# The opening of a two-block transformer kernel: modulation by columns, and the first products begun pair by pair

## The chip, the cores and the metric

The kernel runs on one core of one Trainium2 chip. The time is device microseconds of one execution. Before the change three runs took 2654.38, 2654.57 and 2656.11 us (median 2654.57). Of the engines, PE is TensorE (matmuls and transposes), DVE VectorE, ACT ScalarE, POOL GpSimd, and SP the engine that issues most DMAs.

## The reference

Two transformer blocks run one after the other on 256 tokens (x) of 1024 features in f32, each with two layers. Only the very start of the first one is touched. There a context of 256 tokens is handled with x, and both are scaled and shifted by a modulation that is computed from c (for x) and c_ctx (for the context):

```python
mod = (silu_c @ ada_w[i] + ada_b[i])[:, None, :]
mod_c = silu_cc @ ada_w[i] + ada_b[i]
sh1, sc1, g1, sh2, sc2, g2 = jnp.split(mod, 6, axis=-1)
...
h = x * (1.0 + sc1) + sh1
hc = ctx * (1.0 + sc1c) + sh1c
y, yc = retention_mixer(h, hc, ret_w_in[j], ret_w_o[j], ret_decay[j], ang_row, ang_col, not last)
```

ada_w[i] is 1024 x 6144: six parts of 1024 columns, of which part 0 is the shift and part 1 the scale of the mixer. The retention mixer multiplies h and hc with ret_w_in, 1024 x 6144: for each of four heads 256 query columns, 256 key columns, 512 value columns and 512 gate columns. Queries and keys of x are rotated, scores of a head are weighted with decays, multiplied with the values, normalised, gated, and multiplied with ret_w_o. What comes after (MLP, a second layer with neighbourhood attention, the second block) is not touched.

## The kernel before

Features lie on the 128 partitions in eight tiles (kt 0 to 7), tokens along the free dimension: 512 of them, x and context side by side. For precision every operand is kept as a high and a low part, and each product is three matmuls (`mm3`). For the activations ACT writes the high part from PSUM (`operand`, line 1186 on), DVE the low part (`low`). For the weights DVE does both: a copy into the high part and a subtraction into the low part, the "split" of a block (lines 1724 and 1726).

All weights come in blocks of 1 MB through a ring of three raw slots. SP issues their DMAs strictly in the order in which PE's program takes or asks for them (`take_raw`, `take_block`, `ask_block`), and block n waits until block n - 3 is released: an ada_w block by the matmul that last used it, a block that is split by its split. `keep_up` decides where in DVE's order a split stands: in front of a piece of DVE's own work, so many blocks ahead of the unit that the piece belongs to. PSUM has eight banks; `open_unit` gives a new unit the bank whose last unit was filled longest ago, and PE waits until that unit has been read. Every engine works strictly in its program's order.

The opening, in PE's order (lines 685 to 706): the bias and c rows are transposed; ACT makes silu of them. `modulation(0, part, n)` multiplies one ada_w block (256 rows of one part's 1024 columns) with silu of c and c_ctx, into four groups of 32 rows of one bank, one for each half of the columns and each of two row tiles. After the four blocks of a part ACT copies the rows to SBUF, `modulation_columns` turns them onto the partitions with four transposes, and DVE adds the bias, then the second row tile (lines 1806 and 1814). Between these blocks PE transposes x and the context (`features_of`, four transposes for each kt). When both parts are done, `operand_x` and `low_x2` apply scale and shift for all eight kt (even ones on ACT, odd ones on DVE) and make the parts. Head 0's queries (`features_by_tokens(("rq", 0), ...)`, 48 matmuls) follow as the kt are ready, then a block of part 2, the keys (48), a block of part 2, and the values in two blocks (`tokens_by_features`, four sums of one bank each) with a block of part 2 behind each. Then come the scores.

DVE has behind the eight low parts: `prescale` (X times a constant, line 1820), the decay table (lines 1938 to 1943), then for queries and keys the rotation (lines 1960 to 1963), with the splits put in between by `keep_up`, the low parts of the values, and the weighting of the scores.

Of the kernel before, what the change touches and what calls it, by code (L numbers as in the profile page):

```python
# [21 lines left out]
ALU = mybir.AluOpType  # L22
# [3 lines left out]
P = 128  # L26
D = 1024
KT = D // P
T = 256
# [45 lines left out]
def constants():  # L75
# [16 lines left out]
    c[:, C_WIN:C_WIN + GRID_W] = np.where((kc >= start) & (kc < start + 16), 0.0, BIG)  # L92
    c[0:4, C_PAIR:C_PAIR + 2] = np.tile(np.eye(2), (2, 1))
    c[:, C_HEAD:C_HEAD + 4] = p[:, None] // NAT_HD == np.arange(4)[None]
# [41 lines left out]
def build(nc, a, out):  # L136

    now = {"layer": 0}
    with ExitStack() as ctx:
# [348 lines left out]
        def _(pe):  # L488
# [199 lines left out]
            pe.wait_ge(out_of(("vec",)), emptied(("vec",)))  # L688
            for n in range(3):
                modulation(0, 0, n)  # L690
            pe.wait_ge(x_in.sem, x_in.at(32))
            ready = features_of("h0", X, range(4), range(2))
            modulation(0, 0, 3)
            modulation(0, 1, 0)
            features_of("h0", X, range(4), range(2, 3))
            modulation(0, 1, 1)
            modulation_columns(0, 0)
            features_of("h0", X, range(4), range(3, 4))
            modulation(0, 1, 2)
            features_of("h0", X, range(4), range(4, 5), {4: unit(("ada", 0, 0))["bank"]})  # L700
            wb = lambda *k: wblock(a["ret_w_in"][0], *k)
            ask_block(wb(0, KT, 0, 2 * P))
            modulation(0, 1, 3)
            modulation_columns(0, 1)
            features_of("h0", X, range(4), range(5, KT), {k: unit(u)["bank"] for k, u in
                                                         ((5, ("ada", 0, 1)), (6, ("mod", 0, 0)), (7, ("mod", 0, 1)))})


            for h in range(RET_HEADS):
                features_by_tokens(("rq", h), h * T, 2, 2 * T, "dve", wb, ready=ready if h == 0 else None)  # L710
                if h == 0:
                    modulation(0, 2, 0)
                features_by_tokens(("rk", h), D + h * T, 2, 2 * T, "dve", wb)
                if h == 0:
                    modulation(0, 2, 1)
                tokens_by_features(("rv", h), KT, 2 * D + h * RET_V, RET_V, range(4), x_op(xh), x_op(xl), "dve", wb,
                                   after=lambda b: h == 0 and modulation(0, 2, 2 + b))
                if h < 3:
                    ask_modulation(0, 3 + h, 0)

                pe.wait_ge(rqk_split.sem, rqk_split.at(2 * h + 2))
                for s in range(4):
# [5 lines left out]
                    close_unit(("rs", h, s), ins)  # L728
                if h == 0:
                    pe.wait_ge(ln_rows_in.sem, ln_rows_in.at(32))  # L730
                    transposes(("ln",), "dve", [W[0:64, P:2 * P]])
# [3 lines left out]
                for k in range(4):  # L735
                    pe.wait_ge(out_of(("rs", h, k)), emptied(("rs", h, k)))
                    for tt in range(4 if k >= 2 else 2):
# [5 lines left out]
                        if k == 3:  # L743
                            close_unit(("ro", h, tt), ins)
                tokens_by_features(("rg", h), KT, 4 * D + h * RET_V, RET_V, range(4), x_op(xh), x_op(xl), "act", wb)
                if h < 3:
                    ask_modulation(0, 3 + h, 1)
# [430 lines left out]
        def _(act):  # L1178
# [101 lines left out]
            act_(small[:, 8:16], small[:, 0:8], ACT.Exp).then_inc(act_part.sem, act_part.up())  # L1280
            for part in range(2):
                mod_row(0, part)
            act.dma_start(r_tab, a["consts"][:, C_ABS:C_ABS + 1536].rearrange("p (a b) -> p a b", a=4)).then_inc(tab_in.sem, tab_in.up())
            operand_x("h0", 0, 0)

# [382 lines left out]
        def _(dve):  # L1668
# [127 lines left out]
            def modulation(layer, part):  # L1796

                keep_up(("mod", layer, part), 0 if layer == 0 and part < 2 else 1)
                dve.wait_ge(psum_full.sem, filled(("mod", layer, part)))
# [116 lines left out]
            v.memset(silc[:, 2 * KT:48], 0.0)  # L1916
            keep_up(("vec",))
            dve.wait_ge(psum_full.sem, filled(("vec",)))
# [700 lines left out]
```

## Time and profile before

| | us |
|---|---|
| median of three runs | 2654.57 |
| the profiled execution | 2655.95 |
| its span, first to last instruction | 2654.1 |
| PE busy | 2591.1 (98%) |
| DVE busy | 2011.6 (76%) |
| ACT busy | 609.2 (23%) |

Times in the rows are us from the span's start, unless marked ns. "PEclk" and "clock" are the TensorE clock that was granted, 1.00 for the full 2.4 GHz and 0.50 for 1.2 GHz. A matmul's duration is modelled to its end; when matmuls follow each other the difference of two starts is what one costs. In a timeline, instructions of one kind that follow each other are merged (x4), and the bracket tells how long the engine had been idle and what ended that.

### The profile page before, as it was taken

What the parts mean: (1) busy time and instruction counts of PE and PEld (TensorE: products, weight loads), DVE (VectorE), ACT (ScalarE), POOL (GpSimd) and SP (SyncE); (2) the same over time, 40 slices, a digit from 0 to 9 for tenths busy, and PEclk for the clock granted to TensorE, in tenths of its full rate; (3) what the DMA queues carried; (4) which work ended last, traced back from release to release, by engine and by line L of the source; (5) the groups of instructions that cost most, each with busy time, mean ns of one, the idle gap of its engine ahead of it and who ended that gap; (6) DMA issues with size and microseconds to landing.
All of it is one profiled execution on the core that took longest, in us unless ns stands there. A gap on an engine that the chain in (4) does not pass through costs nothing.

```text
span 2654.1 us, 31763 instructions
## 1 busy us (share of the span) xinstructions
PE 2591.1 (98%) x13076; PEld 2119.4 (80%) x13076; DVE 2011.6 (76%) x2196; ACT 609.2 (23%) x1288; POOL 111.6 (4%) x90
## 2 busy tenths in 40 slices
PE   6999999999999999999999999999999999999999
PEld 3788888888877875899788888788888888878887
DVE  4687796978657758878877878787687778878776
ACT  2122121311221147222110332420121023352001
POOL 0000000000000012100000001010000000100000
PEclk8999999999999999999999999999999999999999
DMA  7433342444543633556555545355565555434653
GB/s 269 158 125 114 111 143 69 133 159 159 174 152 109 211 73 65 186 189 192 171 179 178 183 143 183 112 185 174 174 210 183 181 174 168 156 131 149 202 184 124
DMA packets 252000, 420.34 MB, mean 158 GB/s; under 512 B 35520, under 2 KB 93312, under 8 KB 251856
## 3 DMA queue, kind: packets, MB, share of 16 engines
q1 hardware_dynamic: 248352, 410.09, 47.5%
q0 software_dynamic: 2272, 5.07, 0.7%
q10 hardware_dynamic: 1232, 3.15, 0.3%
q8 instruction: 104, 1.70, 0.3%
q14 instruction: 40, 0.33, 0.0%
HBM read 417.22 MB, written 1.05 MB: 158 GB/s over the span
## 4 chain that ended last, share of the span: by engine, by line
PE 90%; DVE 5%; ACT 2%; issue 1%; DMA 1%; ACTq 0%; POOL 0%; DVEq 0%
PE psum L490 86%; PE psum L504 3%; DVE wgt_lo L1726 1%; DVE wgt_hi L1724 1%; DMA X<-ctx 1%; DVE psum L2061 0%; ACT xh L1180 0%; ACT n_prob_b L1180 0%; ACT W L1180 0%; PE psum L799 0%; ACT L1180 0%; DVE n_probT L2072 0%; DMA raw<-ada_w 0%; DVE xl L1735 0%; DVE xl L1747 0%
## 5 line engine op out<-in xcount | busy, mean ns | idle before, releaser
L1726 DVE TENSOR_TENSOR wgt_lo<-raw,wgt_hi 128x2048 fp32r<-128x2048 f32 (+2 forms) x336 | 761.9, 2268 | 11.5
L490 PE MATMUL psum<-wgt_hi,xh 128*128 128x512 f32 (+1 forms) x1744 | 683.7, 392 | 2.7 <-DVE xl L1735 2.0
L490 PE MATMUL psum<-wgt_hi,xl 128*128 128x512 f32 (+1 forms) x1744 | 676.6, 388 | 0.0
L490 PE MATMUL psum<-wgt_lo,xh 128*128 128x512 f32 x1728 | 669.9, 388 | 0.0
L1724 DVE CAST wgt_hi<-raw 128x2048 fp32r<-128x2048 f32 (+2 forms) x336 | 410.7, 1222 | 130.9 <-PE psum L490 120.7
L490 PEld LDWEIGHTS psum<-wgt_hi,xh 128*128 128x128 f32 x1744 | 327.9, 188 | 72.0 <-issue 8.3
L490 PEld LDWEIGHTS psum<-wgt_hi,xl 128*128 128x128 f32 x1744 | 327.7, 188 | 66.6
L490 PEld LDWEIGHTS psum<-wgt_lo,xh 128*128 128x128 f32 x1728 | 324.9, 188 | 63.0
L490 PE MATMUL psum<-wgt_hi,yh 128*128 128x512 f32 x928 | 364.9, 393 | 1.5 <-DVE wgt_lo L1726 1.0
L490 PE MATMUL psum<-wgt_hi,yl 128*128 128x512 f32 x928 | 361.6, 390 | 0.0
L490 PE MATMUL psum<-wgt_lo,yh 128*128 128x512 f32 x928 | 361.4, 389 | 0.0
L490 PE MATMUL psum<-xh,wgt_hi 128*128 128x512 f32 (+2 forms) x784 | 271.7, 347 | 10.7 <-DVE xl L1735 5.8
L490 PE MATMUL psum<-xl,wgt_hi 128*128 128x512 f32 (+2 forms) x784 | 270.1, 344 | 0.0
L490 PE MATMUL psum<-xh,wgt_lo 128*128 128x512 f32 (+2 forms) x784 | 269.9, 344 | 0.0
L490 PEld LDWEIGHTS psum<-wgt_hi,yh 128*128 128x128 f32 x928 | 174.2, 188 | 44.1 <-issue 6.4
L490 PEld LDWEIGHTS psum<-wgt_hi,yl 128*128 128x128 f32 x928 | 174.2, 188 | 36.7
L490 PEld LDWEIGHTS psum<-wgt_lo,yh 128*128 128x128 f32 x928 | 174.3, 188 | 34.8
L1180 ACT ACTIVATE W<-psum 128x512 f32<-128x512 f32 (+2 forms) x150 | 77.3, 515 | 535.0 <-PE psum L490 524.8
L1180 ACT ACTIVATE W<-psum,small 128x512 f32<-128x512 f32 (+2 forms) x100 | 64.6, 651 | 498.7 <-PE psum L490 498.5
L490 PEld LDWEIGHTS psum<-xh,wgt_hi 128*128 128x128 f32 (+1 forms) x784 | 147.2, 188 | 35.3 <-issue 11.5
L490 PEld LDWEIGHTS psum<-xh,wgt_lo 128*128 128x128 f32 (+1 forms) x784 | 147.3, 188 | 18.3
L490 PEld LDWEIGHTS psum<-xl,wgt_hi 128*128 128x128 f32 (+1 forms) x784 | 147.3, 188 | 18.0
(225 smaller groups left out, 2188.8 us busy)
## 6 DMA issues: line engine op xcount, KB each, us to landing
raw<-mlp_w SPq DMA_DIRECT2D x64, 1024.0 KB, 5.4
raw<-w_in SPq DMA_DIRECT2D x60, 1024.0 KB, 5.0
raw<-ada_w SPq DMA_DIRECT2D x48, 1024.0 KB, 5.3
raw<-ffn_w_gate SPq DMA_DIRECT2D x40, 1024.0 KB, 5.1
raw<-ffn_w_up SPq DMA_DIRECT2D x40, 1024.0 KB, 5.2
raw<-ffn_w_down SPq DMA_DIRECT2D x40, 1024.0 KB, 5.1
raw<-ret_w_in SPq DMA_DIRECT2D x24, 1024.0 KB, 5.1
raw<-nat_w_in SPq DMA_DIRECT2D x12, 1024.0 KB, 5.4
```

The source lines that it names most:

```text
L490: return pe.matmul(o, l, r, start=start_, stop=stop, skip_group_check=True)
L504: ins = pe.transpose(o[0:m, at:at + n], t, ident[0:n, 0:n])
L1180: return nc.scalar.activation(o, i, f, **k)
L1724: v.tensor_copy(wgt_hi[:, s % RING, :size], r).then_inc(high_done.sem, high_done.up())
L1726: v.tensor_tensor(wgt_lo[:, s % RING, :size], r, wgt_hi[:, s % RING, :size], ALU.subtract).then_inc(split_done.sem, split_done.up())
```

## The change

The eight blocks of ada_w's parts 0 and 1 are taken by columns. A quarter q covers the 256 columns of features 2q and 2q + 1 of part 1 and then of part 0, all 1024 rows; a block is 8 x 256 elements on each partition, in runs of 1 KB. `head_rows(q)` multiplies both blocks into one bank, two of eight row tiles in each of four groups of 32 rows. `head_columns(q)` sums the groups and turns them onto the partitions in one step: a matmul with a constant that has ones at p % 32 == 0 and 1 (C_PAIR, new values). DVE adds the bias with one instruction for each part. x and context are transposed two kt at a time (`turn`), scaled, shifted and split into operands pair by pair, and head 0's query and key sums stay open in four banks and take each pair's products (`head_product`, 12 matmuls of a name and a pair). The splits of the query block and of the key block stand in DVE's order behind pair 0 and behind pair 1. Part 2's blocks come one place later, the fourth behind the scores, and the first block of part 3 is asked for behind the gate products.

```diff
+            def head_rows(q):
+                key = ("hr", q)
+                o = open_unit(pe, key, "act")
+                for i, part in enumerate((1, 0)):
+                    c0 = part * D + 2 * q * P
+                    r, block = take_raw(pe, a["ada_w"][0][:, c0:c0 + 2 * P].rearrange("(k p) n -> p k n", p=P))
+                    for n in range(2):
+                        for j in range(4):
+                            kt = 4 * n + j
+                            ins = mm(o[32 * j:32 * j + 32, 2 * i * P:2 * (i + 1) * P], silc[:, 2 * kt:2 * kt + 32],
+                                     r[:, 2 * kt * P:2 * (kt + 1) * P], n == 0, n == 1)
...
+            def head_columns(q):
+                pe.wait_ge(out_of(("hr", q)), emptied(("hr", q)))
+                o = open_unit(pe, ("hc", q), "mod")
+                for m in range(4):
+                    ins = mm(o[:, 2 * m:2 * m + 2], mod_rows[0][:, m * P:(m + 1) * P], cst[:, C_PAIR:C_PAIR + 2], True, True)
...
+            def head_product(name, q):
+                keys = [((name, 0), j) for j in range(2)]
...
+                for kt, j in [(2 * q + i, j) for j in range(2) for i in range(2)]:
+                    if j == 0:
+                        pe.wait_ge(out_of(("h0", kt)), emptied(("h0", kt)))
+                    ins = mm3(outs[j], wh[:, kt, j * P:(j + 1) * P], wl[:, kt, j * P:(j + 1) * P], xh[:, kt, :], xl[:, kt, :],
+                              kt == 0, kt == KT - 1)
...
+            head_rows(0)
             pe.wait_ge(x_in.sem, x_in.at(32))
...
+            turn(0)
+            head_columns(0)
             ask_block(wb(0, KT, 0, 2 * P))
...
+            head_rows(1)
+            head_product("rq", 0)
+            turn(1)
+            head_columns(1)
+            ask_block(wb(0, KT, D, 2 * P))
+            head_product("rq", 1)
+            head_product("rk", 0)
+            head_rows(2)
+            head_product("rk", 1)
+            turn(2)
+            head_columns(2)
+            head_rows(3)
+            head_product("rq", 2)
+            turn(3)
+            head_columns(3)
+            ask_block(wb(0, 4, 2 * D, BANK))
+            head_product("rk", 2)
+            head_product("rq", 3)
+            head_product("rk", 3)
...
+            for q in range(4):
+                act.wait_ge(psum_full.sem, filled(("hr", q)))
+                if q:
+                    act.wait_ge(psum_full.sem, filled(("hc", q - 1)))
+                act_(mod_rows[0], bank_of(("hr", q))).then_inc(act_out.sem, act_out.up())
+                if q == 2:
+                    act.dma_start(r_tab, a["consts"][:, C_ABS:C_ABS + 1536].rearrange("p (a b) -> p a b", a=4)).then_inc(tab_in.sem, tab_in.up())
...
-            modulation(0, 0)
-            modulation(0, 1)
-            dve.wait_ge(mod_ready.sem, mod_ready.now())
-            low_x2("h0", 0, 0)
+            for q in range(4):
+                dve.wait_ge(psum_full.sem, filled(("hc", q)))
...
+                affine_x("h0", 2 * q + 1, 0, 0)
+                for kt in (2 * q, 2 * q + 1):
+                    low(("h0", kt), xl[:, kt, :], xh[:, kt, :], 0)
+                if q < 2:
+                    keep_up(("h0", 2 * q + 1), 1)
             prescale(range(4))
```

How the instructions stand. On PE, from the last ada_w block of parts 0 and 1 to the first query products, before ("cst,W" with 128 columns is modulation_columns, "cst,X" the transposes of x):

```order
L490 MATMUL psum<-raw,silc 32x512 [waits raw_in2]
L490 MATMUL psum<-raw,silc 32x512 x3
L504 MATMUL psum<-cst,W 128x128 [waits dve_out,act_out]
L504 MATMUL psum<-cst,W 128x128 x3
L504 MATMUL psum<-cst,X 128x128 [waits act_out]
...
L490 MATMUL psum<-xh,wgt_hi 128x512 [waits dve_out,split_done]
```

On PE in the changed kernel, from pair 1's second ada_w block to the second query group (the first query group's other matmuls left out):

```order
L490 MATMUL psum<-raw,silc 32x256 [waits raw_in1]
L490 MATMUL psum<-raw,silc 32x256 x7
L490 MATMUL psum<-xh,wgt_hi 128x512 [waits dve_out,split_done]
...
L504 MATMUL psum<-cst,X 128x128 [waits dve_out]
L504 MATMUL psum<-cst,X 128x128 x3
L504 MATMUL psum<-cst,X 128x128 [waits act_out]
L504 MATMUL psum<-cst,X 128x128 x3
L490 MATMUL psum<-cst,W 128x2 [waits dve_out,act_out]
```

The transposes of x, which all stood ahead of the first product, now stand in pairs, those of a pair behind a group of products of the pair before.

On DVE in the changed kernel, from pair 0's bias to pair 1's (L1995 the bias, L1820 scale and shift, L1798 the low parts, L1787 and L1789 the split of the query block):

```order
L1995 SCALAR_TENSOR_TENSOR mod<-psum,vt 128x4 [waits psum_full]
L1995 SCALAR_TENSOR_TENSOR mod<-psum,vt 128x4
L1820 TENSOR_SCALAR psum<-psum,mod 128x256 [waits psum_full,mod_ready]
L1820 TENSOR_SCALAR psum<-psum,mod 128x256
L1798 TENSOR_TENSOR xl<-psum,xh 128x512 [waits act_part,psum_full] x2
L1787 CAST wgt_hi<-raw 128x2048 [waits raw_in2]
L1789 TENSOR_TENSOR wgt_lo<-raw,wgt_hi 128x2048 [waits high_done]
L1995 SCALAR_TENSOR_TENSOR mod<-psum,vt 128x4 [waits psum_full]
```

The query block's split, which stood between the two parts' bias, now stands behind pair 0's low parts.

On DVE behind the last low part, before (the decay table, then the rotation of the queries):

```order
L1943 TENSOR_SCALAR W<-W 128x384
L1960 TENSOR_TENSOR W<-psum,cst 128x256 [waits act_part,psum_full,dve_own]
L1961 TENSOR_TENSOR W<-W,cst 128x256
L1963 TENSOR_TENSOR W<-W 128x256 [waits dve_own]
L1960 TENSOR_TENSOR W<-psum,cst 128x256 [waits act_part,psum_full]
```

The same place in the changed kernel (L2016 is the end of the decay table):

```order
L2016 TENSOR_SCALAR W<-W 128x384
L1787 CAST wgt_hi<-raw 128x2048 [waits raw_in1,dve_own]
L1789 TENSOR_TENSOR wgt_lo<-raw,wgt_hi 128x2048 [waits high_done]
L1787 CAST wgt_hi<-raw 128x2048 [waits psum_full,raw_in1]
L1789 TENSOR_TENSOR wgt_lo<-raw,wgt_hi 128x2048 [waits high_done]
L2033 TENSOR_TENSOR W<-psum,cst 128x256 [waits act_part,psum_full]
```

Two splits, those of the two value blocks, now stand between the decay table and the rotation.

The PSUM banks of the four value sums of head 0: before, the first three take those of kt 5, 6 and 7, the fourth that of the first query sum. In the changed kernel they take those of kt 6, kt 7, pair 3's columns, and again the first query sum's.

## Rows read from the trace of the kernel before

**Rows 1.** Stages: us; busy us of each engine (instructions); granted clock, DMA share, GB/s.
```profile
20.00:40.00 20.00, 12.95 (x69) 5.21 (x70) 4.00 (x6) 1.19 (x2) 0.00 (x0) 0.76 0.90 330
...
60.00:93.60 33.60, 33.60 (x158) 25.01 (x157) 21.02 (x24) 4.69 (x10) 0.00 (x0) 1.00 0.48 177
...
104.10:2654.10 2550.00, 2515.95 (x12718) 2070.20 (x12718) 1959.75 (x2119) 586.24 (x1243) 111.29 (x85) 1.00 0.48 155
```

**Rows 2.** Chain that ended last: start, us, what.
```profile
51.73 41.88 PE psum L490 x194
...
93.63 5.55 DMA raw<-ret_w_in
...
104.08 35.51 PE psum L490 x164
```

**Rows 3.** PE's timeline, 20 to 140 us: start, us, line, operation, count.
```profile
20.06 1.97 PE L504 MATMUL psum<-cst,X 128*128 128x128 f32 x8 [3.91 <-DMA X<-ctx]
...
39.05 1.12 PE L504 MATMUL psum<-cst,W 128*128 128x128 f32 x4 [0.72 <-ACT W L1180]
...
43.31 0.47 PE L490 MATMUL psum<-xh,wgt_hi 128*128 128x512 f32 x1 [0.59 <-DVE xl L1735]
...
69.29 0.50 PE L490 MATMUL psum<-wgt_hi,xh 128*128 128x512 f32 x1
...
80.40 1.06 PE L490 MATMUL psum<-raw,silc 128*32 128x512 f32 x8
...
105.07 0.63 PE L490 MATMUL psum<-W_fp32r,yh 128*128 128x512 f32 x1
105.50 0.63 PE L490 MATMUL psum<-W_fp32r 128*128 128x512 f32 x1
...
139.43 1.91 PE L504 MATMUL psum<-cst,W 128*128 128x128 f32 x16
```

**Rows 4.** DVE's timeline, 33 to 138 us.
```profile
33.81 1.23 DVE L1724 CAST wgt_hi<-raw 128x2048 fp32r<-128x2048 f32 x1 [5.23 <-DMA raw<-ret_w_in]
35.07 2.29 DVE L1726 TENSOR_TENSOR wgt_lo<-raw,wgt_hi 128x2048 fp32r<-128x2048 f32 x1
...
40.48 0.24 DVE L1814 TENSOR_TENSOR mod<-psum,mod 128x8 f32<-128x8 f32 x2
...
42.48 1.29 DVE L1735 TENSOR_TENSOR xl<-psum,xh 128x512 fp32r<-128x512 f32 x2 [0.72 <-ACT xh L1180]
...
53.94 2.49 DVE L1820 TENSOR_SCALAR X<-X 128x1024 f32<-128x1024 f32 x4
56.46 0.56 DVE L1938 TENSOR_TENSOR W<-W 128x384 f32<-128x384 f32 x1
...
58.86 0.42 DVE L1960 TENSOR_TENSOR W<-psum,cst 128x256 f32<-128x256 f32 x1
...
88.19 2.48 DVE L1689 SCALAR_TENSOR_TENSOR W<-raw,silc,W 128x1024 f32<-128x1024 f32 x2
...
129.46 2.29 DVE L1726 TENSOR_TENSOR wgt_lo<-raw,wgt_hi 128x2048 fp32r<-128x2048 f32 x1
...
136.68 0.69 DVE L2029 TENSOR_TENSOR W<-psum,W 128x512 f32<-128x512 f32 x1 [2.03 <-ACT W L1180]
```

**Rows 5.** DMA queues, 5 to 10 us: packets, MB, share of 16 engines.
```profile
q1 hardware_dynamic: 453, 1.72, 87.4%
q10 hardware_dynamic: 352, 0.23, 14.6%
```

**Rows 6.** DMA queues, 13 to 16 us, x and context alone.
```profile
q10 hardware_dynamic: 323, 1.26, 102.0%
```

**Rows 7.** DMA queues, 29 to 31 us, a ret_w_in block of 1 KB runs alone.
```profile
q1 hardware_dynamic: 672, 0.69, 100.8%
```

**Rows 8.** Stages as in Rows 1, two of 2 us.
```profile
28.00:30.00 2.00, 0.90 (x9) 0.39 (x11) 0.48 (x4) 0.00 (x0) 0.00 (x0) 1.00 0.86 292
...
102.00:104.00 2.00, 0.00 (x0) 0.00 (x0) 1.88 (x5) 0.71 (x2) 0.00 (x0) 0.50 0.79 271
```

More of the change, by code:

```diff
@@ L688, in _ @@
             pe.wait_ge(out_of(("vec",)), emptied(("vec",)))
-            for n in range(3):
-                modulation(0, 0, n)
-            pe.wait_ge(x_in.sem, x_in.at(32))
[L692 to L699, printed above, removed]
@@ L700, in _ @@
-            features_of("h0", X, range(4), range(4, 5), {4: unit(("ada", 0, 0))["bank"]})
-            wb = lambda *k: wblock(a["ret_w_in"][0], *k)
-            ask_block(wb(0, KT, 0, 2 * P))
[L703 to L706, printed above, removed]
+            def head_rows(q):
[9 more added lines that the diff above has]
+                                     r[:, 2 * kt * P:2 * (kt + 1) * P], n == 0, n == 1)
+                    if i == 0:
+                        ins.then_inc(weights_used.sem, weights_used.up())
+                        block["release"] = (weights_used, weights_used.sent)
+                    else:
+                        close_unit(key, ins)
+                        block["release"] = (psum_full, unit(key)["full"])
@@ new lines, in head_columns @@
+            def head_columns(q):
[3 more added lines that the diff above has]
+                    ins = mm(o[:, 2 * m:2 * m + 2], mod_rows[0][:, m * P:(m + 1) * P], cst[:, C_PAIR:C_PAIR + 2], True, True)
+                close_unit(("hc", q), ins)
+            first = {}
+            def head_product(name, q):
+                keys = [((name, 0), j) for j in range(2)]
+                if q == 0:
+                    first[name] = take_block(pe, wb(0, KT, 0 if name == "rq" else D, 2 * P)), [open_unit(pe, key, "dve") for key in keys]
+                (wh, wl, n), outs = first[name]
+                for kt, j in [(2 * q + i, j) for j in range(2) for i in range(2)]:
[3 more added lines that the diff above has]
+                              kt == 0, kt == KT - 1)
+                    if kt == KT - 1:
+                        close_unit(keys[j], ins)
+                if q == 3:
+                    release(n, key=keys[1])
@@ new lines, in _ @@
+            wb = lambda *k: wblock(a["ret_w_in"][0], *k)
+            turn = lambda q: features_of("h0", X, range(4), range(2 * q, 2 * q + 2))
+            head_rows(0)
+            pe.wait_ge(x_in.sem, x_in.at(32))
+            turn(0)
+            head_columns(0)
+            ask_block(wb(0, KT, 0, 2 * P))
+            head_rows(1)
[4 more added lines that the diff above has]
+            head_product("rq", 1)
@@ L718, in _ @@
-                if h < 3:
+                                   after=lambda b: h == 0 and modulation(0, 2, 1 + b))
+                if 0 < h < 3:
                     ask_modulation(0, 3 + h, 0)
@@ L729, in _ @@
                 if h == 0:
+                    modulation(0, 2, 3)
                     pe.wait_ge(ln_rows_in.sem, ln_rows_in.at(32))
@@ L1280, in _ @@
             act_(small[:, 8:16], small[:, 0:8], ACT.Exp).then_inc(act_part.sem, act_part.up())
[L1281 to L1284, printed above, removed]
+            for q in range(4):
[5 more added lines that the diff above has]
+                    act.dma_start(r_tab, a["consts"][:, C_ABS:C_ABS + 1536].rearrange("p (a b) -> p a b", a=4)).then_inc(tab_in.sem, tab_in.up())
+                act.wait_ge(out_of(("hc", q)), emptied(("hc", q)))
+                operand(("h0", 2 * q), xh[:, 2 * q, :], [((s * T, (s + 1) * T), *columns_of(0, 0)(2 * q, s)) for s in range(2)])
+                act.wait_ge(affine_done.sem, affine_done.next())
+                operand(("h0", 2 * q + 1), xh[:, 2 * q + 1, :])
             for h in range(RET_HEADS):
@@ L1796, in modulation @@
             def modulation(layer, part):
-                keep_up(("mod", layer, part), 0 if layer == 0 and part < 2 else 1)
+                keep_up(("mod", layer, part), 1)
                 dve.wait_ge(psum_full.sem, filled(("mod", layer, part)))
```

21 lines of the change are left out of this document (14 added, 7 removed).

## The prediction

> **What bounds the kernel now.** I read the stages first [rows 1], then the chain that ended last [rows 2], then the single instructions of PE and DVE in the opening [rows 3, 4], and at last the queues that feed it [rows 5 to 7]. After 104.1 us PE is busy 2516 of 2550 us at the full clock, and the change moves nothing there but one sum; a gain or a loss must come from the first 104 us. In these PE is filled from 60 to 93.6. Ahead of that it waits for x until 20.06 [rows 3] and then for ada_w, with a clock of 0.76 on average from 20 to 40 [rows 1]. Behind it stands a chain of its own [rows 2]: PE's work up to 93.6 releases a ring slot, a ret_w_in block lands 5.55 us later, DVE splits it and only then multiplies the scores for which PE waits, until 104.08. These 10.5 us follow in any case, so the opening counts by how far it moves that release. PE goes without a wait from 51.73 to there [rows 2]; the values start at 69.29 [rows 3].
>
> **What the change does, part by part.** Scale and shift come as four pairs of ada_w blocks, 256 columns each, in place of two times four row blocks: eight blocks either way, and sixteen matmuls of 256 columns where eight of 512 were, the same columns. DVE's second adds go (0.27 us from 40.48 to what followed at 40.75 [rows 4]). The 96 products of head 0's queries and keys (48 from 69.29 to 80.40 less 0.2 for the change of weights: 0.227 us each [rows 3]) are cut into eight groups of 12, 2.7 us each, which PE runs as each pair of x tiles is ready. What this adds is order. PE has the transposes of pair 1 behind the first query group, and this waits for the split of the query block, which DVE has behind pair 0. So transposes, columns, operand, split and products stand one behind the other, where before all transposes lay under DMA.
>
> The prices. Eight transposes: 1.97 us at the low clock (0.50 granted, 1.2 GHz), 1.0 at the full one (2.4 GHz). Columns: four matmuls now write 2 columns in place of 128; between nothing and the 1.12 us of the four transposes at the low clock [rows 3]. I take 0.8 there and 0.5 at the full clock, nearer to the transposes, since loading the stationary side stays. From columns to operand: before, columns end at 40.17, the first product starts at 43.31, the second low part ends at 43.77 [rows 3, 4]; without the adds 2.9 and 3.3 us. A split: from 33.81 to 37.36, 3.6 with its start [rows 4]. A group of 12 at the low clock, where starts are 0.43 us apart [rows 3]: 5.2.
>
> When x arrives. Before, its transposes start at 20.06. x lies on another queue than the weights, and where both had work they took turns piece by piece: 352 pieces of the one beside 453 of the other between 5 and 10 us [rows 5]. ada_w's pieces are now 1 KB in place of 4 KB: 672 in 2 us are 0.048 us each on 16 engines [rows 7], against 0.149 for 323 in 3 us [rows 6]. The 22 small pieces an engine ahead of x wait 0.10 us less each, so the constants, which PE saw at 10.0, come at about 7.8; the 32 of x then take turns with 1 KB pieces, 32 x 0.197 = 6.3 us, and x is there at 14.1, with its landing 15.0. The bounds: 14, and the 20.06 of before. The weights pay: three blocks of 64 pieces an engine, x and the small ones take 9.2 + 4.8 + 0.9 us from 2.1, so the query block is there at 17, pair 1's ada_w at 20.1 and 23.1, landed 23.6.
>
> A rule speaks against this estimate. The Trainium skill (DMA: Bandwidth & Descriptors, "Queues, rings and completion order") says that an engine drains a whole packet from one ring before it turns to the next, and that 9 to 17 descriptors are typical of one. If the 1 KB pieces were drained in such groups, x would gain nothing; [rows 5] count single pieces of either queue, near one to one. The time that it would make is the rival "x late" below. The same page ("Specifications") gives 512 B as enough for line rate, by which 1 KB pieces would cost as much as 4 KB; [rows 6, 7] show 421 and 345 GB/s, 2.5 and 3.05 us a block. By the page the wait for pair 3 below would be some 0.5 us shorter.
>
> **The sum**, on the clock of the profiled execution. Pair 0: x 15.0, transposes and columns at the low clock (PE hardly works between 11 and 15) 2.8, operand 3.3, split 3.6: 24.7. PE's ada_w products of pair 1 end at 24.6 to 25.5, so the first query group starts at 25.0. PE is idle for most of 18 to 25, and [rows 8] show the low clock after a wait of 5 us; so 5.2 for the group, 2.8 for transposes and columns: 33.0. Operand 3.3 and key split 3.6: 39.9, with the second query group beside the split. First key group 2.7, pair 2's ada_w 1.9, second key group 2.7, transposes and columns 1.5: 48.7. To the first product 2.9: 51.6. But pair 3's ada_w stands ahead of it in PE's order. Its second block is asked for when PE has used the first of pair 2 (43.7) and lands after 5.55 us [rows 2], 0.55 more for 1 KB pieces and 1.9 for the 768 KB of tables that ScalarE asks for beside it (at [rows 6]'s rate): 51.7, with its products 52.6. Third query group 2.7, transposes and columns 1.5, operand 3.3: the last low part ends at 60.1. PE ends queries and keys 4.8 later, at 64.9, where before it took its next block at 68.3.
>
> This lead is lost on DVE. Behind the last low part stand, in its order, scaling X 2.5, the decay table 2.4 and only then the split of the first value block, 3.6 [rows 4]: 68.6. Before, that split lay under the key products. The values start at 68.6 in place of 69.29, 0.7 us gained. Then a wait that is new: DVE has the split of the second value block, too, ahead of the rotation of queries and keys. That block is asked for at 68.6 (the split just made frees its slot), lands 5.55 later, is split for 3.6, and the first rotation takes 1.3 (three instructions from 58.86 [rows 4]): 79.1. The fourth value sum takes the PSUM bank of the first query sum, which that rotation frees; PE comes to it after 36 products, 8.2 us, at 76.8. Cost 2.3 us. Before, the rotation was done by 60.1.
>
> From there to the release PE has what it had: 48 products, a block of part 2, 48, a block. The third block of part 2 takes the place of the fourth, which now lies in the wait for the scores and costs nothing there. Behind that wait DVE has four passes over one more ada_w block (3.9 us: 2.48 for two of them [rows 4], 1.4 for the lighter two) ahead of the splits of ret_w_o. The second of these ended at 131.75, the gating of values behind it at 137.4, since ScalarE's last came late, and PE wanted it at 139.43 [rows 3, 4]. 3.9 us later the split ends at 135.7, four gates of 0.69 at 138.5: hidden by ScalarE's lateness; without that cover 1 to 2 us.
>
> Sum: -0.7 + 2.3 = 1.6 us slower, 2657.5 against the profiled execution's 2655.95. The median of before is 2654.57, 1.4 below that, so I forecast 2656.2. A measurement of this kernel tells 0.2% (5.3 us) from no change; 1.6 lies within.
>
> **Rivals.** *X late* (by the rule above, or because the first blocks pass ahead of x): pair 0 starts at 20.06, 5.1 later, of which the wait for pair 1's ada_w hides 0.3: +6.4, 2661.0. For it stands the order of arrival before, against it the counts of [rows 5]. *A second fall of the clock*, slower as well: PE is idle for 2.9 us between columns 1 and the second query group, and again until the key split. If the clock falls there, the second query group ends 1.2 us behind the split, and of the 8.8 us of work that follow 3.4 at the full rate take twice that: +4.6, in all +6.2, 2660.8. It decides from 3.7 us lost. For it: the 0.76 of 20 to 40; against it: in 28 to 30 PE was busy 0.90 of 2 us and the clock stayed full [rows 8]. *The clock stays up*: transposes, columns and the first query group at the full clock give back 4.2; if the block moved into the wait for the scores keeps it up there too, the nine slow matmuls after 104 [rows 3] give 1.8 more: 2652.0 to 2650.2; with pair 3's ada_w in time 1.0 more, 2649.2, faster. For it: pair 1's ada_w lies in the first gap; against it: it fills 2 of 9 us. *The groups lead to nothing because DMA sets the pace*: ten blocks and x take 10 x 3.05 + 2 x 2.5 us from 2.1, done by 38, ahead of the 51.7 at which the ring lets pair 3 land; it would cost nothing beyond the sum, 2656.2 as well.
>
> **How the numbers follow.** Forecast 0.43, DMA's pace 0.05, x late 0.13, second fall 0.17, clock up 0.17, others 0.05. The forecast's own range is 2654 to 2659. The bounds of x move it by -1 and +4.8, those of the columns (four times) by -2 and +1. Slower by over 0.2%: most of x late and of the second fall, 0.24. Faster by over 0.2%: over half of clock up and some of the others, 0.13. Within: 0.63. 2649.5 to 2662.5 leaves 2 in 10 out.
>
> **What would show it.** Right: transposes of x at about 15; a first query group from about 25 with starts 0.43 us apart; the first value split ending near 68.6; PE waiting some 2 us for DVE at the fourth value sum; the wait for the scores starting near 95 and lasting as before. Wrong: transposes still at 20; value products before 65; no wait at the fourth sum; a wait for gated values near 140.

## The result, and the profile after

The changed kernel takes 2659.64 us (median of 21 runs, 2657.53 to 2660.91). The kernel before, run beside it 21 times, takes 2655.60. The ratio is 1.0015 with a 95% interval of 1.0009 to 1.0021: about 4.0 us slower, 2.4 to 5.6. That lies within the 0.2% that the prediction called no change, on the slower side, and just above the forecast's own range of 2654 to 2659. The point forecast, 2656.2, was 3.4 too low: 2.4 of that is the change (+4.0 where +1.6 was forecast), 1.0 is the kernel before, whose median was 2654.57 when the forecast was made. The profiled execution took 2660.23 us, with a span of 2658.1. In each of three runs below one execution was far out (12264.89, 6949.19 and 3861.52 us) and is left out of the median.

The stages of the changed kernel, in the same columns as [rows 1]:

```profile
20.00:40.00 20.00, 14.26 (x68) 9.67 (x69) 10.19 (x16) 4.75 (x9) 0.00 (x0) 0.92 0.71 226
...
107.90:2658.00 2550.10, 2517.28 (x12718) 2071.80 (x12718) 1962.85 (x2123) 586.25 (x1243) 111.29 (x85) 1.00 0.48 156
```

From the end of the wait for the scores to the end of the program both kernels need 2550 us. The whole difference lies ahead of it: PE resumed at 104.08 [rows 2] and now at 107.92. The chain that ended last, in the changed kernel:

```profile
27.38 5.49 PE psum L490 x12
...
37.70 13.38 PE psum L490 x68
...
55.53 3.06 PE psum L490 x12
...
63.56 1.36 DVE X L1883 x3
...
68.40 1.24 DVE wgt_hi L1787
69.66 2.30 DVE wgt_lo L1789
71.98 5.11 DMA raw<-ret_w_in
...
81.85 16.18 PE psum L490 x76
98.05 4.97 DMA raw<-ret_w_in
...
107.92 7.99 PE psum L490 x27
```

Before, PE worked from 51.73 to 93.63 without a wait [rows 2]. Now the chain leaves PE three times between 27.38 and 81.85: twice for DVE and ScalarE, and the third time for a stretch on DVE with a DMA in it. PE's timeline shows where it waits (the bracket is the idle time just before, and what ended it):

```profile
17.08 1.97 PE L504 MATMUL psum<-cst,X 128*128 128x128 f32 x8 [2.22 <-DMA X<-ctx]
18.84 1.71 PE L490 MATMUL psum<-cst,W 128*128 128x2 f32 x8
...
24.84 1.93 PE L490 MATMUL psum<-raw,silc 128*32 128x256 f32 x16 [0.92 <-DMA raw<-ada_w]
27.38 0.80 PE L490 MATMUL psum<-xh,wgt_hi 128*128 128x512 f32 x1 [0.60 <-DVE wgt_lo L1789]
...
28.40 0.63 PE L490 MATMUL psum<-xh,wgt_lo 128*128 128x512 f32 x1
28.83 0.63 PE L490 MATMUL psum<-xh,wgt_hi 128*128 128x512 f32 x1
...
32.67 1.48 PE L504 MATMUL psum<-cst,X 128*128 128x128 f32 x8
33.98 0.95 PE L490 MATMUL psum<-cst,W 128*128 128x2 f32 x8
37.70 0.79 PE L490 MATMUL psum<-xh,wgt_hi 128*128 128x512 f32 x1 [2.77 <-DVE xl L1798]
...
43.83 0.39 PE L490 MATMUL psum<-xh,wgt_lo 128*128 128x512 f32 x1
44.05 0.39 PE L490 MATMUL psum<-xh,wgt_hi 128*128 128x512 f32 x1
...
72.01 0.50 PE L490 MATMUL psum<-wgt_hi,xh 128*128 128x512 f32 x1 [2.22 <-DVE wgt_lo L1789]
...
81.85 0.50 PE L490 MATMUL psum<-wgt_hi,xh 128*128 128x512 f32 x1 [1.39 <-DVE W L2036]
...
107.92 0.47 PE L490 MATMUL psum<-W_fp32r 128*128 128x512 f32 x1 [3.18 <-DVE yh L2050]
...
140.20 3.81 PE L490 MATMUL psum<-cst,mod 128*128 128x128 f32 x32 [0.51 <-DVE W L2102]
```

The values start at 72.01 where they started at 69.29 [rows 3]: 2.7 us later, not 0.7 earlier. The wait at the fourth value sum (81.85) is the one that was forecast, 1.39 us in place of 2.3. And in both query groups starts of matmuls are 0.43 us apart, from 43.83 on 0.23: both ran at the low clock. Between them the clock had been full: pair 1's columns (33.98) took 0.95 us, pair 0's (18.84) 1.71. So it rose behind the first group, near 33.5, fell again in the 2.77 us that PE waited for pair 1's low parts, and rose again near 43.8.

### The profile page after: what moved, and what is told of

It reads as the page before. It is cut to its first block, busy times and chain, and to the rows that moved or that the text cites. A ratio compares the mean times of both kernels' runs of the same rounds, so it can differ in the third digit from the quotient of the medians.

```text
span 2658.1 us, 31954 instructions
## 1 busy us (share of the span) xinstructions
PE 2598.5 (98%) x13164; PEld 2129.6 (80%) x13164; DVE 2011.0 (76%) x2196; ACT 610.3 (23%) x1290; POOL 111.6 (4%) x90
## 4 chain that ended last, share of the span: by engine, by line
PE 88%; DVE 6%; ACT 2%; issue 2%; DMA 1%; ACTq 0%; POOL 0%; DVEq 0%; POOLq 0%
PE psum L490 85%; PE psum L504 3%; DVE wgt_lo L1789 1%; DVE wgt_hi L1787 1%; DMA X<-ctx 0%; DVE psum L2134 0%; ACT xh L1236 0%; ACT n_prob_b L1236 0%; PE psum L855 0%; ACT L1236 0%; DMA raw<-ret_w_in 0%; ACT W L1236 0%; DVE n_probT L2145 0%; PE psum L648 0%; DVE xl L1798 0%
## 5 line engine op out<-in xcount | busy, mean ns | idle before, releaser
L1789 DVE TENSOR_TENSOR wgt_lo<-raw,wgt_hi 128x2048 fp32r<-128x2048 f32 (+2 forms) x336 | 761.9, 2268 | 11.5
L1787 DVE CAST wgt_hi<-raw 128x2048 fp32r<-128x2048 f32 (+2 forms) x336 | 410.1, 1220 | 134.5 <-PE psum L490 118.9
L1236 ACT ACTIVATE W<-psum 128x512 f32<-128x512 f32 (+3 forms) x152 | 78.5, 516 | 540.1 <-PE psum L490 515.2
```

The source lines that it names most:

```text
L1236: return nc.scalar.activation(o, i, f, **k)
L1787: v.tensor_copy(wgt_hi[:, s % RING, :size], r).then_inc(high_done.sem, high_done.up())
L1789: v.tensor_tensor(wgt_lo[:, s % RING, :size], r, wgt_hi[:, s % RING, :size], ALU.subtract).then_inc(split_done.sem, split_done.up())
```

## The experiments

Each time is set against runs of the kernel before on the same chip; "against the changed kernel" is the difference of two such differences (the changed kernel's is +4.0). All are edits of the changed kernel. The interval of a run's difference against before is about 2.4 us either way, the changed kernel's 1.6, so that a difference of less than some 3 us against the changed kernel is not clear of noise by the times alone.

| run | median | against before | ratio, 95% |
|---|---|---|---|
| value split ahead of scaling X | 2656.74 | +1.2 | 0.9995 to 1.0013 |
| rotation ahead of second value split | 2658.13 | +2.6 | 1.0001 to 1.0018 |
| pair 1 turned ahead of first group | 2654.77 | -0.7 | 0.9991 to 1.0009 |
| these three | 2651.31 | -4.2 | 0.9975 to 0.9993 |
| products behind all pairs | 2663.30 | +7.2 | 1.0016 to 1.0035 |
| x by halves | 2657.54 | +1.4 | 0.9995 to 1.0013 |
| fillers in PE's waits | 2654.27 | -1.9 | 0.9985 to 1.0003 |
| three reorderings and fillers | 2648.28 | -6.9 | 0.9968 to 0.9986 |
| the same, pairs 2 and 3 earlier | 2648.29 | -6.9 | 0.9966 to 0.9985 |

**What stands behind the last low part on DVE.** First value split ahead of X and the decay table:

```diff
+            keep_up(("h0", 7), 1)
             prescale(range(4))
```

> The changed kernel with the first value block's split moved ahead of X's scaling and the decay table in DVE's order. Theory A (the loss stands in DVE's order behind the last pair): the split ends near 67.1 in place of 71.95, the values start when PE is ready, near 69.9 (queries, keys and a block of part 2 end at 69.8), no wait at the fourth value sum is left or at most 1 us; the release before the last wait moves from 98.0 to about 94.5, and the time is 3 to 3.5 us below the changed kernel's, within 1 us of before. Rival B (the opening's low clock and late pairs set the end, DVE's tail only fills a wait): PE's wait moves elsewhere, the time stays within 1 us of the changed kernel's, 4 us above before.

2.8 us below the changed kernel and 1.2 above before, a little short of theory A, and not clear of noise by itself. In its profile the split lies under the key products:

```profile
60.54 1.22 DVE L1787 CAST wgt_hi<-raw 128x2048 fp32r<-128x2048 f32 x1
61.79 2.29 DVE L1789 TENSOR_TENSOR wgt_lo<-raw,wgt_hi 128x2048 fp32r<-128x2048 f32 x1
64.00 2.49 DVE L1883 TENSOR_SCALAR X<-X 128x1024 f32<-128x1024 f32 x4
```

PE then waits neither for the first values nor at the fourth sum: 2.22 and 1.39 us are gone. The order on DVE that was named in the prediction does cause these two waits. (All of this profile is some 3 us earlier for another reason, the clock; see the last section.)

The other end of that order, the query rotation ahead of the second value split:

```diff
-                        keep_up(((name, h), d))
+                        keep_up(((name, h), d), 0 if h == 0 and name == "rq" else 2)
```

> The changed kernel with the rotation of head 0's queries moved ahead of the second value block's split in DVE's order. Theory A: the wait of 1.4 us at the fourth value sum goes and nothing else moves: 1.4 us below the changed kernel, 2.6 above before. Rival B: the keys' rotation, now behind the split, makes the scores later by more than that, or nothing changes in the time; 0 to 2 us slower than the changed kernel.

1.4 us below the changed kernel, as much as the wait at the fourth sum had cost, and no such wait is left. The difference is smaller than the noise; the trace carries it.

**What stands ahead of it on PE.** Pair 1's transposes and columns ahead of the first query group:

```diff
             head_rows(1)
-            head_product("rq", 0)
             turn(1)
             head_columns(1)
             ask_block(wb(0, KT, D, 2 * P))
+            head_product("rq", 0)
             head_product("rq", 1)
```

> The changed kernel with pair 1's transposes and columns ahead of the first query group in PE's order. Theory A (pairs stand one behind another because transposes wait behind products): pair 1's low parts come at about 32 in place of 38.2, the key split ends near 35.6 in place of 41.7, all later pairs 5 to 8 us sooner, values from about 65, time 5 to 8 us below the changed kernel and 1 to 4 below before. Rival C (DMA and the ring set the pace of pairs 2 and 3): the last low part moves by under 2 us, and so does the time.

4.7 us below, just short of the 5 to 8 expected. Transposes, columns, operand, key split and the second query group no longer stand behind 5.3 us of slow products, and PE's wait of 2.77 us for pair 1's low parts is gone: they came at 33.6 in place of 38.2. The key split ended at 38.0 in place of 41.7, later than the 35.6 expected; 0.89 us of that DVE waited for the key block.

All three together:

> The three edits together. Theory A: they add up, values from about 62, no wait at the fourth sum, time 8 to 11 us below the changed kernel, 4 to 7 below before. Rival C: no more than the two of DVE's order together, 3.5 to 4.5 us below the changed kernel, about that of before.

8.2 us below the changed kernel and 4.2 below before, at the near end of theory A; the three alone make 8.9 (2.8, 1.4 and 4.7).

**Do the open sums themselves cost?** All products behind all four pairs:

```diff
+            head_rows(3)
+            turn(3)
+            head_columns(3)
+            ask_block(wb(0, 4, 2 * D, BANK))
+            for name in ("rq", "rk"):
+                for q in range(4):
+                    head_product(name, q)
```

> The changed kernel with one part of the change undone: the 96 query and key products of head 0 come in one piece behind all four pairs (rq's four groups, then rk's), and the ada_w products, transposes and columns of the four pairs run one behind the other; the columns, the layout of ada_w and DVE's order stay. Theory (the interleaving costs more than it fills: pairs 1 and 2 stand behind product groups that run at the low clock, and these hold back the slots of the ring): the last low part ends near 45 us in place of 63.6, the second query split and the first value split are made under the products, the values start at 64 to 67 (72.0), the bank wait at the fourth value sum is gone; 6 to 9 us below the changed kernel, that is 2 to 5 below before. Rival (the groups fill PE while ada_w arrives, and without them that time is lost): last low part at 45 to 48, products of 21.8 us or more from there, values start 70 to 72, 0 to 2 us below the changed kernel.

3.1 us above the changed kernel: my theory fell. The rival's mechanism held, and cost more than it had said (0 to 2 us below the changed kernel). Without products between them, the pairs wait for ada_w, 11.5 us in six waits where the changed kernel waits 3.3 us in three:

```profile
35.52 1.93 PE L490 MATMUL psum<-raw,silc 128*32 128x256 f32 x16 [5.15 <-DMA raw<-ada_w]
...
47.44 1.93 PE L490 MATMUL psum<-raw,silc 128*32 128x256 f32 x16 [1.88 <-DMA raw<-ada_w]
```

In this order, then, starting the products early gains; what loses is the order around it. How much of the gain is the filled waits and how much the clock is not separated: in this profile PE ran at the low clock until 51.0 (16 products of ada_w took 1.93 us each time; 1.07 at the full clock, in the run with fillers below). The last low part did come earlier (55.2 in place of 63.6), though not at the 45 that I had expected: SP issues in order, and pair 2's ada_w stands behind the key block, whose slot is free only when the query split ends (27.2 in this profile). I had left that out.

**Did x's arrival set the late start?** Four transfers by halves of the columns:

```diff
+            for c in range(2):
+                for k, x in enumerate((a["x"], a["ctx"])):
+                    act.dma_start(X[:, k * TT:(k + 1) * TT, c * BANK:(c + 1) * BANK],
+                                  x[0][:, c * BANK:(c + 1) * BANK].rearrange("(t p) n -> p t n", p=P)).then_inc((x_in, x_in2)[c].sem, (x_in, x_in2)[c].up())
```

> The changed kernel with x and ctx fetched by halves of their columns (four transfers of 512 KB, columns 0 to 511 first), so that pairs 0 and 1 can be turned before the whole of x has landed. Theory 'x's arrival set the late start' (17.08 where 15.0 was forecast): transposes of pair 0 near 15, first query group 25 to 25.5 in place of 27.4, about 2 us below the changed kernel. Rival 'the ada_w blocks of pair 1 set it' (landed 24.84, products to 26.8, all queues busy up to 24): transposes near 15, operand and split of pair 0 two us earlier, but the first query group not before 26.8; gain at most 0.6, values start 71.4 to 72.

```profile
14.53 1.09 PE L505 MATMUL psum<-cst,X 128*128 128x128 f32 x8 [0.90 <-DMA X<-ctx]
...
25.07 1.94 PE L491 MATMUL psum<-raw,silc 128*32 128x256 f32 x16 [0.93 <-DMA raw<-ada_w]
...
26.94 0.79 PE L491 MATMUL psum<-xh,wgt_hi 128*128 128x512 f32 x1
...
30.91 0.40 PE L491 MATMUL psum<-xh,wgt_hi 128*128 128x512 f32 x1
```

The transposes come 2.55 us earlier, the first query group 0.44: pair 1's ada_w sets it, as the rival said. The median is 2.6 us lower all the same, where the rival allowed 0.6; by the times alone that is not clear of noise. In this profile the transposes ran at the full clock (1.09 us in place of 1.97), the first query group at the low one up to 30.9, and the second at the low one only from 37.7 to 41.1, where the changed kernel was low up to 33.5 and from 37.0 to 43.8. That would explain it; that x's earlier work made the clock rise earlier is not shown, since it rose at 30.0 in another execution without that edit (last section).

**What does the clock cost?** Thirty matmuls that only keep PE busy, in the waits for x, for pair 1's two ada_w blocks and for its low parts:

```diff
+            def idle(o, n):
+                for _ in range(n):
+                    mm(o[:, 0:P], ident, ident, True, True)
...
+                if key == ("h0", 0):
+                    idle(o, 8)
+                    pe.wait_ge(x_in.sem, x_in.at(32))
...
+                    if q == 1:
+                        idle(o[:, 2 * i * P:2 * (i + 1) * P], (6, 4)[i])
...
+            first["rk"] = [open_unit(pe, (("rk", 0), j), "dve") for j in range(2)]
+            idle(first["rk"][0], 12)
             head_product("rq", 1)
```

> The changed kernel with 30 matmuls of 128 columns (identity by identity) put into PE's waits of the opening: 8 ahead of x, 6 and 4 ahead of the two ada_w blocks of pair 1, 12 ahead of the second query group; they go into banks whose first real product writes over them, and change no output. Theory 'the low clock in the two query groups costs' (starts 0.43 us apart from 27.4 to 43.8): first group in 2.7 to 4 us in place of 5.3, turn and key split 1.3 to 2.6 earlier, second group and what follows at 0.23: first key group at 38.5 to 41 in place of 43.0, values start 68 to 70, 3 to 5 us below the changed kernel. Rival 'the clock does not follow this work, or the wait for pair 1 only gets longer': starts stay 0.43 apart and the time is that of the changed kernel, up to 2 us above where the fillers outlast the waits.

```profile
16.96 1.09 PE L511 MATMUL psum<-cst,X 128*128 128x128 f32 x8
...
25.86 0.50 PE L490 MATMUL psum<-xh,wgt_hi 128*128 128x512 f32 x1
26.20 0.40 PE L490 MATMUL psum<-xl,wgt_hi 128*128 128x512 f32 x1
26.43 0.40 PE L490 MATMUL psum<-xh,wgt_lo 128*128 128x512 f32 x1
...
37.40 0.50 PE L490 MATMUL psum<-xh,wgt_hi 128*128 128x512 f32 x1 [1.01 <-DVE wgt_lo L1800]
...
66.16 0.50 PE L490 MATMUL psum<-wgt_hi,xh 128*128 128x512 f32 x1 [2.25 <-DVE wgt_lo L1800]
```

5.9 us below the changed kernel, a little over what the theory expected, with work added and none taken away. Transposes take 1.1 us in place of 2.0, products start 0.23 apart from the first one on, the first key group stands at 37.40 in place of 42.99, and the values 5.85 us earlier. By the medians the low clock of the opening is the largest cost that a single edit removes, though 5.9 is not apart by the noise from the 4.7 of turning pair 1 earlier. It is not all removed: behind the 2.25 us wait for the values the clock fell once more, and starts are 0.43 us apart from 66.74 to 69.73.

**All of it, and one step more.** The fillers (three in place of twelve ahead of the second query group) with the three reorderings:

> All of the single edits together: the fillers in PE's waits (3 in place of 12 ahead of the second query group, since its wait is short here), turn and columns of pair 1 ahead of the first query group, the first value split ahead of scaling X and the decay table, and the first rotation ahead of the second value split. Theory (clock, DVE's order at pair 1 and DVE's order behind pair 3 are separate costs): transposes and ada_w products of pair 1 at the full clock, first query group at 27.5 to 28 in place of 29.5, first key group near 35 in place of 36.5, then all of it 1.5 to 2 us earlier than with the three reorderings alone: 2650 to 2651, some 9 us below the changed kernel. Rival (the reorderings have taken the clock's gain already, since the clock rose at 29 without fillers there): 2652 to 2653 as without fillers.

Below the theory's range: 10.9 us below the changed kernel, and at 0.9977 the fastest with the next one; it beats both kernels. Against the reorderings alone the fillers bring 2.7 us, with intervals that overlap, so that this part is not shown. In the profile of the reorderings alone the clock rose at 29.0 and stayed up to 97.2, so there was less left for them to remove. Then transposes and columns of pairs 2 and 3 earlier in PE's order:

```diff
             head_rows(2)
-            head_product("rk", 1)
             turn(2)
             head_columns(2)
+            head_product("rk", 1)
             head_rows(3)
-            head_product("rq", 2)
             turn(3)
             head_columns(3)
             ask_block(wb(0, 4, 2 * D, BANK))
+            head_product("rq", 2)
```

> As the run with all edits together, and in PE's order turn and columns of pair 2 also ahead of the second key group, those of pair 3 ahead of the third query group. Theory (DVE's chain from columns to the low parts still makes PE wait there, 0.9 us, and PE has products enough to lie beside it): the wait for the third query group is gone, the last low part and with it the first value split come 2 to 3 us earlier on DVE, values start 0.9 us earlier: 2649 to 2650. Rival (pair 3's ada_w, whose second block waits for a ring slot that pair 2 frees, now stands ahead of 2.7 us of products): PE waits 1 to 2 us for ada_w, the time stays or is up to 2 us higher.

No difference in time. PE resumed with the scores 1.9 us earlier (94.25 against 96.12), but it then took 33.31 us to the gates in place of 32.06: twelve products ran at the low clock there, against six (from 94.25 and from 96.12 to where starts are 0.23 apart). So the gain of 1.9 was mostly given back behind the wait, in these two profiles.

**The passes ahead of ret_w_o's splits.** The first block of part 3 asked for ahead of the scores again:

```diff
-                if 0 < h < 3:
+                if h < 3:
                     ask_modulation(0, 3 + h, 0)
```

> The changed kernel with one block put back: the first ada_w block of part 3 is asked for ahead of the scores, as before, so that DVE has four passes fewer behind the scores. Theory (the 3.9 us of these passes were not wholly hidden): PE's wait of 0.5 us for gated values near 140 is gone and the transposes follow the resumed scores by 35.4 us as before in place of 36.1. Rival (ScalarE's last gate sets it): the wait stays.

```profile
109.09 0.77 PE L490 MATMUL psum<-W_fp32r 128*128 128x512 f32 x1 [6.69 <-DVE yh L2048]
...
141.39 3.73 PE L490 MATMUL psum<-cst,mod 128*128 128x128 f32 x32
```

The wait for the gates is gone, as the theory said. The transposes still follow the resumed scores by 35.9 us (144.96 and 109.09), as in the changed kernel (143.84 and 107.92), and not by 35.4: eleven products behind the scores ran at the low clock, against eight. And the wait for the scores became 6.69 in place of 3.18 us: DVE now had two splits ahead of the scores (from 100.75 to 107.8) where it has one. This is one execution, 2662.21 us; in it the block's old place costs 3.5 us of waiting for the scores and saves 0.51 at the gates.

## Why the prediction was right, and where it was off

**The sign and the mechanism held.** The lead of the first products was to be lost on DVE behind the last low part. From there to the values it took 8.45 us (63.56 to 72.01); 8.5 was forecast. The first run, which moves the split out, shows that this order is what PE waits for. The new wait at the fourth sum came where it was named. Its size was off: the block landed after 5.11 us where I took 5.55, split and rotation were 0.2 shorter, and PE came to the sum 0.2 later, so 1.39 in place of 2.3.

**The step that failed is the opening up to that last low part**, 60.1 forecast and 63.56 measured. Step by step:

| step | forecast | measured |
|---|---|---|
| pair 0's transposes | 15.0 | 17.08 |
| second ada_w block of pair 1 landed | 23.6 | 24.84 |
| first query group starts | 25.0 | 27.38 |
| key split ends | 39.9 | 41.71 |
| pair 2's columns end | 48.7 | 52.76 |
| third query group starts | 52.6 | 55.53 |
| last low part ends | 60.1 | 63.56 |

*First, the price of the transfers.* x was the step with the widest bounds, and it was 2.1 us late (1.1 of that already at the constants ahead of it, which PE saw at 8.88 where 7.8 was forecast). The run by halves shows that this hardly mattered: pair 1's ada_w, 1.2 us late, held the first group in any case. The queues of the changed kernel from 2 to 24 us, and from 10 to 13 us (packets, MB, share of 16 engines):

```profile
q1 hardware_dynamic: 5141, 5.19, 73.5%
q10 hardware_dynamic: 1072, 2.36, 28.0%
```

```profile
q10 hardware_dynamic: 254, 0.97, 79.9%
q1 hardware_dynamic: 255, 0.24, 23.2%
```

One for one, 254 beside 255: the turns that the forecast read from [rows 5] are right. Equal counts alone would also come of groups of equal size, but the starts show single pieces: of the 238 pieces of 4 KB that start from 10 to 13 us, 217 have another one starting 0.194 to 0.201 us later, which is one piece of either kind (0.197 in the forecast). The price was too low. 73.5% of 22 us on 16 engines are 0.0503 us for each of 5141 pieces, not the 0.048 of [rows 7]; over the 320 pieces of an engine in five blocks that is 0.7 us. x and the small pieces took 0.28 x 22 = 6.2 us of an engine, not 5.7. Together 1.2 us, the lateness of pair 1 (the two shares add to 101.5%, so up to 0.3 of this may be counted twice). The Trainium skill (DMA: Bandwidth & Descriptors, "Queues, rings and completion order") lets an engine drain a packet of typically 9 to 17 descriptors from one ring before it turns to the next. This trace shows single pieces, so the mechanism of *x late* was not there, and the transposes started at 17.08, not at 20.06.

*Second, the clock.* The forecast had the low clock for the first query group, and that was right (5.3 us, 5.2 forecast). It rose in the transposes behind it, so that pair 1's transposes and columns took 2.3 us, not 2.8. For the second group the forecast took the full clock, beside the key split. Here the rival *a second fall of the clock* came as it was described: the clock fell while PE waited, the group ran at the low one and ended 1.28 us behind that split (42.99 and 41.71; 1.2 in the rival). The other part of its price did not come: of the 3.4 us for work that follows only 0.5, since the clock rose at 43.8, two products into the next group. The fall is not certain in this program: in the last run, with the same instructions up to the values, the clock stayed up through the same wait, and the values started 2.2 us earlier (next section). The fillers show the size of what I had held for settled: the clock of the whole opening is worth some 5.9 us here. *The clock stays up* was given 0.17 and -4.2 us; it is what the fillers make.

*Third, the columns.* I took 0.8 us at the low clock and 0.5 at the full one; they took 1.71 and 0.95 (18.84 and 33.98). Each of their eight instructions starts as long after the one before it as a transpose does (0.21 and 0.11 us), though it writes 2 columns. In pairs 2 and 3, where nothing hides it, transposes and columns took 1.8 us in place of 1.5.

*Against it,* two terms went the other way: pair 3's ada_w came in time, so the forecast's 1.0 us of waiting for it was not spent (PE waited 0.9 for pair 2's low parts there, which the forecast had as well), and the last wait, from the release at 98.05 to the scores at 107.92, took 9.87 us, not 10.45 [rows 2].

The 3.5 us of the opening, added up: the first query group 2.4 late; from there to the end of the key split 0.6 gained; the second fall 1.8; the columns of pairs 2 and 3 0.6; the wait for pair 3's ada_w 1.1 less; some 0.3 at the starts of the groups.

**One cover was not there.** I costed the passes over part 3's block at nothing, since ScalarE was late at the gates; PE waited 0.51 us for DVE at 140.20. The last run removes that wait by removing the passes.

The sum as measured, against the forecast's +1.6: values 3.4 later, the wait at the fourth sum 0.9 shorter, the last wait 0.6 shorter, the gates 0.5: +4.0. Two terms that it leaves out cancel: 0.3 more from the values to the release beside that wait, and 0.3 less behind the scores. That the time still came within the forecast's 0.2% is in part luck: an opening 3.4 us too late was offset by waits that were shorter than forecast.

What stays open: why the clock rises when it does (next section), and so how much of the run by halves, and of any one profile here, is its edit.

## What to carry to other kernels

Interleaving products with the arrival of their operands gains only if the next operand's preparation does not queue behind the products: put the short producing steps (transposes, columns, splits) ahead of the long consuming ones on each engine, and look at what stands behind the last of them. (For pair 1 this showed; for pairs 2 and 3 it brought nothing more.) In an opening that waits often, price every product at the low clock unless a row shows otherwise; a few matmuls that do nothing in the waits were worth at least as much here as the best single reordering. When several arrivals feed one start, the one to price with care is the last, and the others are hidden.

## What the runs showed of the hardware that was not expected

**The granted clock is not told ahead of its first change.** In the rows of stages (column PEclk, the last but two) the changed kernel has 1.00 from the start of the span: for pair 0's columns, for the first query group and for pair 1's columns alike.

```profile
18.00:20.00 2.00, 2.00 (x12) 2.00 (x11) 0.00 (x0) 0.00 (x0) 0.00 (x0) 1.00 1.10 348
27.40:32.70 5.30, 5.30 (x13) 4.03 (x14) 0.00 (x0) 0.04 (x1) 0.00 (x0) 1.00 0.81 262
34.00:36.00 2.00, 0.93 (x10) 0.84 (x8) 0.99 (x4) 0.77 (x2) 0.00 (x0) 1.00 1.11 349
37.70:42.99 5.29, 5.29 (x13) 4.12 (x13) 3.98 (x3) 0.00 (x0) 0.00 (x0) 0.50 0.05 16
```

In the first two of these the spacing is that of the low clock (columns 0.21 us apart, products 0.43), as in the fourth, and in the third that of the full one (columns 0.11 apart). The starts of the transposes change from 0.21 to 0.11 us apart near 33.5; from there on column and spacing agree. The 0.92 of 20 to 40 us is therefore too high, and ahead of the first change spacing is the reading to use.

**The clock is not the same in executions of the same instructions.** Up to the second query group the changed kernel, the first two experiments and the last run have one program on PE, and the first query group starts at 27.3 to 27.5 in each. The clock rose near 33.5 in the changed kernel, at 32.7 where the rotation was moved, at 32.0 in the last run and at 30.0 where the split was moved. Then PE waited 2.8 us in each for pair 1's low parts. Behind that wait the second group was slow up to 43.8 in the changed kernel, up to 42.9 where the rotation was moved, and from 37.0 to 40.3 where the split was moved; in the last run it was not slow at all. The run with the split moved, then the last run:

```profile
29.98 0.46 PE L490 MATMUL psum<-xh,wgt_hi 128*128 128x512 f32 x1
30.28 0.40 PE L490 MATMUL psum<-xl,wgt_hi 128*128 128x512 f32 x1
...
36.61 0.39 PE L490 MATMUL psum<-xh,wgt_lo 128*128 128x512 f32 x1
...
37.60 0.63 PE L490 MATMUL psum<-xh,wgt_lo 128*128 128x512 f32 x1
```

```profile
37.04 0.50 PE L490 MATMUL psum<-xh,wgt_hi 128*128 128x512 f32 x1 [2.77 <-DVE xl L1796]
37.37 0.39 PE L490 MATMUL psum<-xl,wgt_hi 128*128 128x512 f32 x1
...
69.83 0.79 PE L490 MATMUL psum<-wgt_hi,xh 128*128 128x512 f32 x1 [2.23 <-DVE wgt_lo L1787]
```

With the split moved the last low part ended at 60.6 in place of 63.6, ahead of anything that the edit changes; the last run (part 3's block put back), whose edit comes behind the values, started them at 69.83 in place of 72.01. So the clock alone is 2 to 3 us in one profile. The scores of the run with the split moved resume 6.9 us earlier than in the changed kernel, while its median is 2.8 lower. One profile of an opening says less than the median of eleven runs.
